# Folding a layer norm's scale and shift into the modulation, and three up tiles in one loop over the inputs

### What does this kernel compute?

```python
mod = silu(c) @ w_ada + b_ada
sh1, sc1, g1, sh2, sc2, g2 = split(mod, 6)          # one row per sequence
...
mixed = concat([o_r, o_m], -1) @ w_out
x  = layernorm(DEEPNORM_ALPHA * x + g1 * mixed, ln1_g, ln1_b)
h2 = x * (1.0 + sc2) + sh2
f  = square(relu(h2 @ w_up)) @ w_down
x  = layernorm(DEEPNORM_ALPHA * x + g2 * f, ln2_g, ln2_b)
```

### What was edited?

The scale and shift of the first layer norm are multiplied into the modulation's coefficients ahead of time (four small VectorE instructions in the attention stage), so the normalised tile is modulated directly; the residual gets its scale and shift from GpSimd in the instruction that multiplied it by ALPHA. The samples' modulation on VectorE takes two tiles in one instruction. The first three up tiles run in one loop over the input tiles, three matmuls for each of them per input tile. Two more buffers hold rounded weights, so that the weights of the first four up tiles are rounded ahead of their products, that of the fourth in the middle of the norm's loop. The first quarter is taken out of the hardware loop on TensorE and VectorE.

```diff
--- before.py
+++ after.py
@@ -156,8 +156,8 @@
         self.mark(ins)
         self.wait()
 
-    def enter(self, it, per):
-        self.base, self.k, self.it, self.per = self.base + self.k, 0, it, per
+    def enter(self, it, per, start=0):
+        self.base, self.k, self.it, self.per = self.base + self.k - start * per, 0, it, per
 
     def leave(self, times):
         assert self.k == self.per, (self.k, self.per)
@@ -350,11 +350,18 @@
         w_hi, o = carve(0, 2, KT, P, of=arena_hi)
         o_hi, _ = carve(4320, KT, NTOK, of=arena_hi)
         f_hi, o = carve(o, KT, NTOK, of=arena_hi)
+        w_hi_b, _ = carve(o + 8 * NTOK, KT, P, of=arena_hi)
         f_lo, o = carve(o, KT, NTOK, of=arena_hi)
+        assert 8 * NTOK >= KT * P
         lnb, o = carve(o, 8, NTOK)
         relu, o = carve(o, 2, NTOK)
         relu_sq, o = carve(o, 2, NTOK)
         x_hi, o = carve(o, KT, NTOK, of=arena_hi)
+        w_hi_a, o = carve(o, KT, P, of=arena_hi)
+
+        def high_weights(g, m):
+            early = {KT: w_hi_a, KT + 1: w_hi_b}
+            return early[g] if isinstance(g, int) and g in early else w_hi[:, m % 2]
         y_rows, _ = carve(0, 3, D)
 
         ident = const[:, C_ID:C_ID + P]
@@ -786,7 +793,8 @@
             centre(0)
             for k in range(KT):
                 pool.wait_ge(h_split, KT + k + 1)
-                pool.tensor_scalar(xT[:, k, :], xT[:, k, :], ALPHA, None, ALU.mult).then_inc(xa2_ready, 1)
+                pool.tensor_scalar(xT[:, k, :], xT[:, k, :], par[:, P + 64 + k:P + 65 + k], par[:, P + 80 + k:P + 81 + k],
+                                   ALU.mult, ALU.add).then_inc(xa2_ready, 1)
 
             def square(q, m):
                 wait(pool, up_relu, q * KT + (m + 1))
@@ -1115,24 +1123,17 @@
             for n in range(KT):
                 squares(0, n)
 
-            def norm(r, gcol):
+            def norm(r):
                 act.wait_ge(ln_var, r + 1)
                 act.activation(lnb[:, 3, :], lnb[:, 3, :], ACT.Sqrt, bias=eps[:, 2:3]).then_inc(ln_std, 1)
-                for k in range(KT):
-                    act.wait_ge(ln_nrm, r * KT + k + 1)
-                    act.activation(xT[:, k, :], xT[:, k, :], ACT.Identity, scale=par[:, gcol + k:gcol + k + 1],
-                                   bias=par[:, gcol + KT + k:gcol + KT + k + 1]).then_inc(ln_x, 1)
-                    if r == 0 and k:
-                        act.wait_ge(ln_x, k)
-                        modulate_prompt(1, k - 1, 64, 48)
-                    if r == 0 and k >= 2:
-                        high_part(1, k - 2, x_hi)
-                if r == 0:
-                    act.wait_ge(ln_x, KT)
-                    modulate_prompt(1, KT - 1, 64, 48)
-                    for k in (KT - 2, KT - 1):
-                        high_part(1, k, x_hi)
-            norm(0, P + 64)
+            norm(0)
+            for k in range(KT):
+                act.wait_ge(ln_nrm, k + 1)
+                modulate_prompt(1, k, 64, 48)
+                if k >= 2:
+                    high_part(1, k - 2, x_hi)
+            for k in (KT - 2, KT - 1):
+                high_part(1, k, x_hi)
 
             def up_copy(q, m):
                 act.wait_ge(tile_mm, q * 2 * KT + (KT + m + 1))
@@ -1146,7 +1147,11 @@
                     up_copy(q, m)
             for n in range(KT):
                 squares(1, n)
-            norm(1, P + 96)
+            norm(1)
+            for k in range(KT):
+                act.wait_ge(ln_nrm, KT + k + 1)
+                act.activation(xT[:, k, :], xT[:, k, :], ACT.Identity, scale=par[:, P + 96 + k:P + 97 + k],
+                               bias=par[:, P + 112 + k:P + 113 + k]).then_inc(ln_x, 1)
             for n in range(1, 12, 2):
                 q = n % 3
                 rows = P if q < 2 else 32
@@ -1809,8 +1814,8 @@
 
                 s, b = (OUT0 + m // 2) % RING, bank[m % 4][:, 0:NTOK]
                 wait(pe, w_split, g + 1)
-                split_product(b, P, w_hi[:, m % 2], slab_lo[s][:, :, (m % 2) * P:(m % 2 + 1) * P], x_hi, x_lo,
-                              ready if m == 0 else None).then_inc(tile_mm, 1)
+                split_product(b, P, high_weights(g, m), slab_lo[s][:, :, (m % 2) * P:(m % 2 + 1) * P], x_hi, x_lo,
+                              ready if ready and m == 0 else None).then_inc(tile_mm, 1)
             for n in range(KT):
                 if n >= 4:
                     pe.wait_ge(x_added, n - 3)
@@ -1823,20 +1828,39 @@
                 pe.matmul(bank[5][:, 0:NTOK], ones, lnb[:, 1, :], start=True, stop=True).then_inc(ln_mm, 1)
             ln_sums(0)
 
-            with pe.Fori(0, 4) as q:
-                for m in range(KT):
+            def first_products(tiles):
+                for m in tiles:
+                    pe.wait_ge(x_added, KT + m - 3)
+                    pe.wait_ge(w_split, KT + m + 1)
+                for k in range(KT):
+                    pe.wait_ge(h_split, KT + k + 1)
+                    for m in tiles:
+                        b, hi = bank[m % 4][:, 0:NTOK], high_weights(KT + m, m)
+                        lo = slab_lo[(OUT0 + m // 2) % RING][:, :, (m % 2) * P:(m % 2 + 1) * P]
+                        pe.matmul(b, hi[:, k, :], x_hi[:, k, :], start=(k == 0), stop=False)
+                        pe.matmul(b, hi[:, k, :], hT_lo[:, k, :], start=False, stop=False)
+                        mm = pe.matmul(b, lo[:, k, :], x_hi[:, k, :], start=False, stop=(k == KT - 1))
+                        if k == KT - 1:
+                            mm.then_inc(tile_mm, 1)
+
+            def quarter(q, tiles):
+                for m in tiles:
 
                     wait(pe, *((x_added, q * KT + (KT + m - 3)) if m < 4 else (up_relu, q * KT + (m - 3))))
-                    product(q * 2 * KT + (KT + m), m, x_hi, hT_lo, lambda k: (h_split, KT + k + 1))
+                    product(q * 2 * KT + (KT + m), m, x_hi, hT_lo, None)
                 for m in range(KT):
                     wait(pe, *((up_relu, q * KT + (KT + m - 3)) if m < 4 else (x_added, q * KT + (KT + m - 3))))
                     product(q * 2 * KT + (2 * KT + m), m, f_hi, f_lo, lambda k: (f_split, q * KT + (k + 1)))
+            first_products(range(3))
+            quarter(0, range(3, KT))
+            with pe.Fori(1, 4) as q:
+                quarter(q, range(KT))
             ln_sums(1)
 
             for n in range(12):
                 g, q = n // 3, n % 3
                 w = P if q < 2 else 32
-                pe.wait_ge(ln_x, KT + 4 * g + 4)
+                pe.wait_ge(ln_x, 4 * g + 4)
                 if n >= 4:
                     pe.wait_ge(y_rows_a if n % 2 else y_rows_d, (n - 4) // 2 + 1)
                 for e in range(4):
@@ -2183,6 +2207,14 @@
             dve.wait_ge(gn_ready, RT)
             dve.wait_ge(lat_kept, 1)
 
+            def per_tile(c):
+                return par[:, c:c + KT].rearrange("p (k o) -> p k o", o=1).to_broadcast([P, KT, 9])
+            shifted = dif288[:, 0:9 * KT].rearrange("p (k n) -> p k n", k=KT)
+            ch.link(dve.tensor_tensor(shifted, mod[:, 64:80, :], per_tile(P + 80), ALU.mult))
+            ch.mark(dve.tensor_tensor(mod[:, 64:80, :], mod[:, 64:80, :], per_tile(P + 64), ALU.mult))
+            ch.link(dve.tensor_tensor(mod[:, 48:64, :], mod[:, 48:64, :], shifted, ALU.add))
+            ch.link(dve.tensor_scalar(par[:, P + 64:P + 96], par[:, P + 64:P + 96], ALPHA, None, ALU.mult))
+
             def mask_and_max(n):
                 q = n % 2
                 nk, Sn, mx = (q + 1) * P, S2[:, q, :], sm[:, q:q + 1]
@@ -2287,10 +2319,13 @@
                 s, c = (OUT0 + m // 2) % RING, slice((m % 2) * P, (m % 2 + 1) * P)
                 if m % 2 == 0:
                     dve.wait_ge(slab_in[s], (g - m) * 2 + slab_ready(OUT0 + m // 2))
-                if not (isinstance(g, int) and g < 2):
+                hi = high_weights(g, m)
+                if isinstance(g, int) and g in (KT + 2, KT + 3):
+                    dve.wait_ge(tile_mm, g - 3)
+                elif not (isinstance(g, int) and g in (0, 1, KT, KT + 1)):
                     dve.wait_ge(tile_mm, g - 1)
-                ch.link(dve.tensor_copy(w_hi[:, m % 2], slab[s][:, :, c]))
-                dve.tensor_tensor(slab_lo[s][:, :, c], slab[s][:, :, c], w_hi[:, m % 2].bitcast(F32), ALU.subtract).then_inc(w_split, 1)
+                ch.link(dve.tensor_copy(hi, slab[s][:, :, c]))
+                dve.tensor_tensor(slab_lo[s][:, :, c], slab[s][:, :, c], hi.bitcast(F32), ALU.subtract).then_inc(w_split, 1)
 
             split_weights(0, 0)
             split_weights(1, 1)
@@ -2332,10 +2367,13 @@
                     dve.wait_ge(x_acc2, r * KT + n)
                     dve.tensor_tensor(lnb[:, 1, :], lnb[:, 1, :], lnb[:, 4 + n % 2, :], ALU.add).then_inc(x_acc2, 1)
             for n in range(KT):
-                split_weights(n + 2, (n + 2) % 8)
+                t = n + 2 if n < KT - 2 else n + 3
+                split_weights(t, t % 8)
                 add_gated(n, 32, n + 1, xa_ready)
```

(31 more changed lines are left out.)

### What does the profiler show before the change?

The page is one execution under the profiler, slowest core; times in us unless marked ns, Lnnn a source line. Parts: engine busy times, 40 slices in busy tenths (PEclk is TensorE's granted clock), DMA queues, the critical chain, the costliest instruction groups (busy, mean ns, idle before and its releaser), DMA issues.

```text
span 1957.2 us, 39325 instructions
## 1 busy us (share of the span) xinstructions
PE 1761.8 (90%) x15968; PEld 1551.0 (79%) x15968; DVE 1136.6 (58%) x1619; ACT 299.3 (15%) x726; POOL 345.2 (18%) x491
## 2 busy tenths in 40 slices
PE   4869999999999896578896799999999999999995
PEld 1359999667667555455796699999999999999994
DVE  0157776445544372233777877666766766666676
ACT  0030002422222233223101400000000000000003
POOL 0000100233332134410312611001100110011113
PEclk9689999989899698788898799999999999999997
DMA  9996553856665534323554155545555455545521
GB/s 326 341 301 221 166 165 114 317 178 225 239 240 173 173 92 128 116 81 101 178 159 143 46 171 172 167 145 163 172 172 162 148 164 172 172 146 161 168 87 49
DMA packets 285804, 333.56 MB, mean 170 GB/s; under 512 B 31923, under 2 KB 231124, under 8 KB 284948
## 3 DMA queue, kind: packets, MB, share of 16 engines
q1 hardware_dynamic: 281634, 324.27, 51.2%
q10 hardware_dynamic: 940, 3.82, 0.6%
q0 software_dynamic: 3072, 3.15, 0.5%
HBM read 323.63 MB, written 7.57 MB: 169 GB/s over the span
## 4 chain that ended last, share of the span: by engine, by line
PE 80%; DMA 6%; DVE 4%; issue 3%; SPq 3%; ACT 2%; POOLq 1%; POOL 0%; ACTq 0%; DVEq 0%
PE bank L1236 20%; PE bank L1238 19%; PE bank L1237 19%; DMA slab<-in_w_ada_dram 5%; PE bank L1294 3%; PE bank L1489 2%; SPq L454 2%; DVE xT L2353 1%; PE bank L1617 1%; PE bank L1195 1%; PE bank L1476 1%; PE bank L1621 1%; SPq L451 1%; PE bank L1207 1%; PE bank L1749 1%
## 5 line engine op out<-in xcount | busy, mean ns | idle before, releaser
L1236 PE MATMUL bank<-arena_hi 128*128 128x288 f32 (+1 forms) x2864 | 855.0, 299 | 38.5 <-DVE hT_lo L1890 28.0
L1238 PE MATMUL bank<-arena_hi,slab_lo 128*128 128x288 f32 (+1 forms) x2864 | 845.1, 295 | 0.0
L1236 PEld LDWEIGHTS bank<-arena_hi 128*128 128x128 f32 (+1 forms) x2864 | 538.8, 188 | 46.8 <-DVE hT_lo L1890 25.9
L1237 PE MATMUL bank<-hT_lo,arena_hi 128*128 128x288 f32 (+2 forms) x1840 | 545.7, 297 | 0.0
L1238 PEld LDWEIGHTS bank<-arena_hi,slab_lo 128*128 128x128 f32 (+1 forms) x2864 | 541.4, 189 | 0.0
L2293 DVE TENSOR_TENSOR slab_lo<-slab,arena_hi 128x2048 fp32r<-128x2048 f32 x144 | 352.1, 2445 | 4.9
L1237 PEld LDWEIGHTS bank<-hT_lo,arena_hi 128*128 128x128 f32 (+2 forms) x1840 | 348.2, 189 | 0.2
L2292 DVE CAST arena_hi<-slab 128x2048 fp32r<-128x2048 f32 x144 | 176.7, 1227 | 276.0 <-PE bank L1238 276.0
L1237 PE MATMUL bank<-arena_hi 128*128 128x288 f32 x1024 | 302.1, 295 | 0.0
L1237 PEld LDWEIGHTS bank<-arena_hi 128*128 128x128 f32 x1024 | 192.2, 188 | 0.0
L795 POOL TENSOR_TENSOR arena<-arena 128x288 f32<-128x288 f32 x64 | 68.2, 1066 | 650.8 <-ACT arena L1141 650.8
(11 more groups left out here) (364 smaller groups left out, 1932.0 us busy)
## 6 DMA issues: line engine op xcount, KB each, us to landing
slab<-in_w_ada_dram SPq DMA_DIRECT2D x48, 2048.0 KB, 9.5
slab<-in_w_up_dram SPq DMA_DIRECT2D x32, 2048.0 KB, 9.2
slab<-in_w_down_dram SPq DMA_DIRECT2D x32, 2048.0 KB, 8.3
slab<-in_w_in_dram SPq DMA_DIRECT2D x16, 2048.0 KB, 8.5
slab<-in_cache_latent_dram SPq DMA_DIRECT2D x128, 128.0 KB, 2.1
slab<-in_w_out_dram SPq DMA_DIRECT2D x8, 2048.0 KB, 8.9
x_park<-xT SPq DMA_DIRECT2D x1, 2304.0 KB, 13.7
xT<-x_park SPq DMA_DIRECT2D x1, 2304.0 KB, 8.6
```

The costliest lines, as they stand in the source:

```text
L1236: pe.matmul(b[0:w, 0:NTOK], w_hi[:, k, 0:w], x_hi[:, k, :], start=(k == 0), stop=False)
L1237: pe.matmul(b[0:w, 0:NTOK], w_hi[:, k, 0:w], x_lo[:, k, :], start=False, stop=False)
L1238: mm = pe.matmul(b[0:w, 0:NTOK], w_lo[:, k, 0:w], x_hi[:, k, :], start=False, stop=(k == KT - 1))
```

### How fast was the old version?

| | |
|---|---|
| time, median of 3 runs | 1955.52 us (1953.71 to 1964.77) |
| the profiled execution | 1958.84 us, span 1957.2 us |
| busy share of the span | PE 90%, PEld 79%, DVE 58%, POOL 18%, ACT 15% |
| chain that ended last | PE 80%, DMA 6%, DVE 4%, issue 3%, ACT 2% |
| rounding a weight tile, DVE L2292 and L2293 | mean 1227 ns and 2445 ns |
| granted TensorE clock over the run | 0.932 |

### Did it help?

Change in run time: -0.48%.

Over 20 runs of each the median went from 1961.07 to 1950.68 us, 10.4 us or 0.53% less. The ratio of the means is 0.9952, interval 0.9935 to 0.9969. That is 0.48% less time, between 0.31% and 0.65%, or 6 to 13 us. The 20 runs of before lie between 1951.07 and 1971.66 us, so the three runs that were known ahead of the prediction (median 1955.52) were on the low side of them.

The account below looks back on a forecast made before the run. The prediction took TensorE around the change to be bound by the first layer norm. Its terms, -12 + 0.5 - 2 + 1 + 1.5, made about -11 us, giving 1944 us, with 1939 to 1951 for 8 in 10.

Parts of the forecast that it names:

- busy without gaps: First three up tiles: TensorE works without gaps from 1084.5 us, all three end near 1105, 12 us earlier than before.
- a later clock or pause: Allowance in the sum for a clock that rises later or a pause: takes back some 2 us, entered as +1.5.
- Two tiles in 2.2 us: Norm's loop: from 1084.5 us on VectorE delivers two input tiles in about 2.2 us, with one pause of 3.5 us.
- near 1100: Norm's loop: VectorE delivers the last input tile near 1100 us.
- The clock step: TensorE in the first up tiles: the clock rises within 5 us of unbroken work, here by 1089 us.
- strongest rival: Clock stays at half through all 144 matmuls, 34.6 us from 1081.4; third tile ends at 1117; 1958 us; no separate chance.
- The loop restart: Feed-forward loop: one of three restarts of about 2 us goes with the peeled quarter, -2 us.
- hardly sooner: Start of the norm: VectorE is slowed while GpSimd subtracts the mean, so the first input tile hardly comes sooner.
- 0.5 us late: After the first three up tiles: the fourth product's weights are ready, the fifth's come 0.5 us late, +0.5 us.
- up to 1 us: Attention stage: four small added VectorE instructions cost up to 1 us, +1 in the sum.
- The likeliest case: Whole kernel: faster by over 0.5%, chance 0.62; within 0.5% had 0.33 and slower 0.05.

### Why the prediction had the mechanism but too large a gain

| to the fourth up tile / to the fifth, us | VectorE pauses in the loop | no pause |
|---|---|---|
| before: one up tile follows the norm, no fold | | 64.7 / 71.1 |
| one tile follows, fold | | 62.6 / 69.0 |
| three tiles, no fold | 60.8 / 67.5 and 60.9 / 67.6 | 56.9 / 64.8 |
| three tiles, fold | 55.3 / 62.0 (the change) | 52.3 / 59.5 |

The table gives the time from the start of the output projection's last matmul to the eviction (ScalarE's copy out of TensorE's bank) of the fourth and of the fifth up tile, in the kernel before, in the change and in five runs that undo one or two of its parts. "Fold" means that the layer norm's scale and shift are multiplied into the modulation's coefficients; the "pause" is VectorE's rounding of the fourth up tile's weights in the middle of the norm's loop, 3.57 us in which it delivers no input tile.

- **The main cause of the gain.** TensorE used to run one up tile while the norm handed over input tiles, and the other two after it. Running three at once puts 96 matmuls into that wait. With the fold and no pause it is worth 10.3 us (62.6 to 52.3), without the fold 7.8 (64.7 to 56.9); to the fifth tile 9.6 and 6.3. The fold is worth 2.0 us with one tile (64.7 to 62.6), but 4.6 once three tiles share the loop. Both together are worth 12.4 us; the change gets 9.4, because the pause takes 3.0 back. The samples' modulation of two tiles in one instruction and the added weight buffers are in every kernel but the one before; their share, inside the 2.0 and the 7.8, was not separated.
- **Part of this gain is the clock.** Of the 144 matmuls of the first three up tiles 57 started at the lower clock before (until 1105.5 us in its profile) and 21 after (until 1097.0). At 0.24 against 0.133 us, 36 matmuls fewer make about 3.9 of the 9.4 us, by estimate; the rest is waiting that was filled.
- **The step that failed: "busy without gaps".** The forecast let TensorE run without a gap from the second input tile on, right through VectorE's rounding of the fourth tile's weights, counted 12 us, and allowed 1.5 for a later clock or pause. In fact TensorE had worked off the seventh input tile, the last before the pause, at 1102.8 us, while the rounding (1100.28 to 1103.85) held back the eighth until 1105.4, and stood idle for 2.72 us. With the rounding moved behind the loop the stretch was 52.3 us: the pause took 3.0 us, twice the allowance, and without it the gain is 12.4 us, the 12 that had been forecast.
- **Its own numbers already had the gap.** Two tiles in 2.2 us, from 1084.5 us on, put the seventh input tile at 1090.0, the end of the pause at 1093.5 and the eighth tile near 1094.6; TensorE, 4.5 us at the lower clock and then at the higher, would by these figures have used up seven tiles by 1093.7. And the last input tile "near 1100" leaves the pause out: 14 tiles at 1.1 us and 3.5 us end at 1103.4. Two sizes then made this gap of about 1 us longer. VectorE took 7.1 us, not 5.5, from the second input tile to the seventh (remainders at 1092.81 and 1099.91), and the clock rose after 3.1 us instead of 4.5, so that TensorE used up its backlog sooner.
- **The clock step held.** The forecast had the granted clock rise within 5 us of unbroken work. It rose at 1097.0 us, 3.1 us after the second input tile started TensorE on unbroken work (1093.92). So its strongest rival, all 144 matmuls at the half clock and 1958 us, did not come about. The windows of the change (window, its length, busy time of TensorE, of its weight loads, of VectorE, ScalarE and GpSimd, granted clock, DMA share, GB/s):

```profile
1095.00:1097.00 2.00, 2.00 (x11) 2.00 (x10) 1.86 (x6) 1.63 (x4) 2.00 (x3) 0.50 0.00 0
1097.00:1099.00 2.00, 2.00 (x16) 2.00 (x16) 1.86 (x5) 1.66 (x4) 2.00 (x3) 0.97 0.00 0
...
1102.50:1105.50 3.00, 0.28 (x4) 0.05 (x2) 2.86 (x6) 0.93 (x2) 2.17 (x1) 1.00 0.00 0
1105.50:1108.00 2.50, 2.50 (x19) 2.50 (x19) 2.36 (x7) 1.76 (x4) 1.92 (x3) 1.00 0.00 0
```

- **The loop restart held.** Taking the first of the four feed-forward quarters out of the hardware loop was forecast at 2 us: TensorE's weight loads waited 6.1 us at the restarts before and 4.0 after.
- **The first input tile was "hardly sooner".** VectorE began its remainder 21.7 us after the output projection's last matmul began, and 21.2 before: 0.5 us later. One more weight rounding stands ahead of the last addition to the residual, which comes 1.0 us later (5.1 us after that matmul, 4.1 before); by VectorE's first remainder half of that is made up.
- **The fifth up tile was forecast 0.5 us late.** It is evicted 6.65 us after the fourth (1129.62 - 1122.97), against 6.41 before: 0.2 us.
- **The four small VectorE instructions in the attention that prepare the fold, "up to 1 us".** They take 0.29, 0.31, 0.30 and 0.26 us. The output projection's last matmul begins at 1067.7, 1066.8 and 1060.5 us in the profiles with them and at 1059.0, 1064.1, 1066.3 and 1058.7 without: a spread of over 7 us within either group, in which they can't be seen. Whether they cost anything stays open.
- **The time.** The forecast was 1944 from a median of 1955.52, a ratio of 0.9941; measured were 1950.68 from 1961.07 and 0.9952. The likeliest case was put at faster by over 0.5%; by the means it came out at 0.48%, with the bound inside the interval, by the medians at 0.53%. In the two profiles the part behind the output projection is 11.6 us shorter, 0.59% of the span, which the interval (0.31% to 0.65%) also holds. That this is near the forecast's 11 us is in part luck: the pause cost twice what was allowed for it, the 1 us for the attention can't be seen, and two executions of the kernel without the fold differ by 2.7 us in this part.

### What carries over to other kernels?

Where a matrix engine follows a slow producer tile by tile, count the products that could use each tile as it comes: the wait is there to be filled. Then follow both engines tile by tile, as either may set the end: with the fold and no pause the consumer ran without a wait from the second tile on, and without the fold it waited again. Anything put on the producing engine inside that loop, such as a 3.5 us rounding, must be weighed by the backlog that the consumer has at that moment. The same rounding behind the loop made the stretch 3.0 us shorter, of which 2.5 were left one tile later, so read a stage past its end before a saving is booked. Judge a part of a change together with the others: the fold was worth 2.0 us with one tile and 4.6 us with three.

### What did the runs show of the hardware?

- Behind an idle time of 2.72 us TensorE went on at a granted clock of 1.00; behind 3.45 and 3.37 us, in two executions of the kernel without the fold, it came back at 0.50 and stayed there for 5.7 and 5.9 us. In the first of them 24 matmuls took 2.6 us longer by it. These are three executions; what else decides was not varied. "TensorE: Matmul & The Clock Gate" in the Trainium skill (What's actually happening) says that idleness takes the array back to 1.2 GHz and that sustained work releases it; these traces agree, with 0.50 behind the longer halts and 1.00 again later.
- While GpSimd ran its two-input subtraction, a VectorE remainder of 288 columns took 1.06 us; beside GpSimd's one-input multiply-add, behind 1094.5 us, 14 remainders had a median of 0.45 (longest 0.68). In the kernel before, a two-input VectorE instruction of this size took 0.46 while GpSimd was idle. "SBUF — State Buffer" in the Trainium skill (Who interferes with whom) says that a VectorE instruction with two SBUF inputs contends with a GpSimd instruction that reads SBUF. The trace agrees for the subtraction; for the multiply-add, which also reads SBUF, the median shows no delay of VectorE. The timeline of the change (start, duration, engine, line, operation), GpSimd and VectorE in either part:

```profile
1080.73 13.79 POOL L792 TENSOR_TENSOR xT<-xT,arena 128x288 f32<-128x288 f32 x16 [6.45 <-DVE arena L2386]
...
1092.81 1.06 DVE L1914 TENSOR_TENSOR hT_lo<-hT,arena_hi 128x288 fp32r<-128x288 f32 x1
...
1107.95 1.87 POOL L796 TENSOR_SCALAR xT<-xT,par 128x288 f32<-128x288 f32 x2 [0.54 <-DVE hT_lo L1914]
...
1108.14 0.45 DVE L1914 TENSOR_TENSOR hT_lo<-hT,arena_hi 128x288 fp32r<-128x288 f32 x1
```
